# Gates by SiLU from PSUM, two bf16 copies on ScalarE, four transposes in the next first half, and another order of constants and weight casts

### Which function is being tuned?

```python
# per batch element: h is (8192, 1024)
h = layer_norm(x, ln_in_g, ln_in_b)
q, k, v, g_ret, x_lru, g_lru, m_ret, m_lru = split(h @ w_in)        # 512, 512, then 6 x 1024 columns
ret = chunk_retention(rotary(q), rotary(k), v)                      # 4 heads, chunks of 64, carried state
ret = head_group_norm(ret, ret_gn_g, ret_gn_b)
ret_branch = (silu(g_ret) * ret) @ w_ret_proj
xc = causal_depthwise_conv(x_lru, conv_w, conv_b)                   # 4 taps
r, i = sigmoid(xc @ w_a + b_a), sigmoid(xc @ w_x + b_x)             # block diagonal, 8 x 128
log_a = -8 * r * softplus(-lam)
hl = scan(exp(log_a), sqrt(-expm1(2 * log_a)) * (i * xc))           # h_t = a_t h_{t-1} + u_t
lru_branch = (silu(g_lru) * hl) @ w_lru_proj
merged = sigmoid(m_ret + b0) * ret_branch + sigmoid(m_lru + b1) * lru_branch
out = layer_norm(2 ** 0.25 * h + merged @ w_out, ln_out_g, ln_out_b)
```

### What does the change do?

The gates GL and G are made by one SiLU of ScalarE out of PSUM, and VectorE's multiplications for them are gone. The bf16 copies of the convolution (`xcb`) and of the retention state (`Sb`) go from VectorE to ScalarE. The items X 4 to 7 of a tile, with their `yn` and `ret`, go from the end of its second half into pass 0 of the next step's first half. Within a pass and a block, items are put in another order on every engine. At the start only four constants are waited for, the ring, the rotary tables and four more constants are loaded after the second pass of A, and of the weight casts only 0 to 3 are issued ahead, the others pass by pass in steps -2 and -1. Each cast is written as "p u f" (unit inside partition).

```diff
 def order_of_items(n, put):
             eput("MR", c0)
             dput("XL", c0)
-            eput("ML", c0)
+            if p == 0:
+                for c in range(4, 8):
+                    eput("X", c)
             dput("XL", c1)
-            eput("PR", c0)
             if p and isA:
                 put("TA", a, (p - 1) * 2)
                 put("TA", a, (p - 1) * 2 + 1)
-            eput("PL", c0)
+            eput("ML", c0)
             eput("MR", c1)
+            eput("ML", c1)
+            eput("PR", c0)
...
             dput("RA", c0)
             dput("RI", c0)
...
-            eput("ML", c1)
-            dput("GL", c0)
+            eput("PL", c0)
             dput("RA", c1)
             dput("RI", c1)
             eput("PR", c1)
+            dput("GL", c0)
             dput("GL", c1)
             eput("PL", c1)
...
-        for c in range(4, 8):
-            dput("X", c)
...
 def act_program(e):
+            def xcb_(t, c):
+                g = t * 8 + c
+                if g >= 2:
+                    e.wait_ge(p_RI, g - 1)
+                e.wait_ge(d_cv, 3 * g + 3)
+                e.copy(xcb[c % 2], xc[c % 2]).then_inc(a_xcb, 1)
...
-                e.activation(tgl[c % 2], pb[plan.bank[("GL", t, c)]][:], AF.Tanh, scale=0.5).then_inc(a_tgl, 1)
+                e.activation(tgl[c % 2], pb[plan.bank[("GL", t, c)]][:], AF.Silu).then_inc(a_tgl, 1)
...
+            def Sb_(t, r):
+                g = t * 8 + r
+                hp = r // NS
+                e.wait_ge(d_S, 2 * (g + 1))
+                e.wait_ge(p_O, g + 1)
+                e.copy(Sb[:, hp * 512:(hp + 1) * 512], S32[:, hp * 512:(hp + 1) * 512]).then_inc(a_Sb, 1)
...
-                e.activation(tg[c % 4], pb[plan.bank[("G", t, c)]][:], AF.Tanh, scale=0.5).then_inc(a_tg, 1)
+                e.activation(tg[c % 4], pb[plan.bank[("G", t, c)]][:], AF.Silu).then_inc(a_tg, 1)
...
                     if isD:
                         xl_(t, c0)
-                    if isE:
-                        tl_(m, c0)
+                    if isE and p == 0:
+                        yn_(m, 4)
+                        yn_(m, 5)
                     if isD:
                         xl_(t, c1)
+                    if isE and p == 0:
+                        yn_(m, 6)
+                        yn_(m, 7)
                     if p and isA:
                         hT_(a, 2 * p - 2)
                         hT_(a, 2 * p - 1)
                     if isE:
+                        tl_(m, c0)
+                    if isD:
+                        xcb_(t, c0)
+                    if isE:
                         tr_(m, c1)
-                    if isD:
+                        tl_(m, c1)
+                    if isD:
+                        xcb_(t, c1)
                         tai_(t, c0)
...
                         av_(t, c0)
-                        tgl_(t, c0)
                         tai_(t, c1)
                         av_(t, c1)
+                        tgl_(t, c0)
                         tgl_(t, c1)
                         sq_(t, c0)
                         sq_(t, c1)
...
                 qkT_(t, 1)
+                Sb_(t, 0)
+                xh_(t, 0)
                 qkT_(t, 2)
...
 def dve_program(e):
-            def xcb_(t, c):
...
-            def tgl_(t, c):
...
-            def tg_(t, c):
...
-                e.wait_ge(d_S, 2 * (g + 1))
-                e.tensor_copy(Sb[:, hp * 512:(hp + 1) * 512], S32[:, hp * 512:(hp + 1) * 512]).then_inc(d_Sb, 1)
...
+                    if isE:
+                        if b % 2:
+                            f1_(m, b // 2)
+                        elif b:
+                            f3_(m, b // 2 - 1)
+                    if isD:
+                        if b == 1:
+                            rot_(t, 6)
+                        gn_(t, b)
+                    if isE and b % 2:
+                        f2_(m, b // 2)
...
 def pool_program(e):
-            e.dma_start(out=wscr_d[0:4], in_=wpack_d[0:4]).then_inc(q_cast[0], 16)
+            def cast(j):
+                e.dma_start(out=wscr_d[4 * j:4 * j + 4].rearrange("u p f -> p u f"),
+                            in_=wpack_d[4 * j:4 * j + 4].rearrange("u p f -> p u f")).then_inc(q_cast[j], 16)
+            cast(0)
             e.dma_start(out=rgw[:].rearrange("p a b c -> p (a b c)"), in_=rgw_d).then_inc(q_rgw, 16)
-            for j in range(1, NG):
-                e.dma_start(out=wscr_d[4 * j:4 * j + 4], in_=wpack_d[4 * j:4 * j + 4]).then_inc(q_cast[j], 16)
-            e.dma_start(out=wout[:], in_=wout_d).then_inc(q_wout, 16)
+            cast(1)
+            cast(2)
+            cast(3)
...
+                    if m == -2:
+                        cast(4 + 2 * p)
+                        cast(5 + 2 * p)
+                    elif m == -1:
+                        if p < 3:
+                            cast(12 + 2 * p)
+                            cast(13 + 2 * p)
+                        else:
+                            e.dma_start(out=wout[:], in_=wout_d.rearrange("k p f -> p k f")).then_inc(q_wout, 16)
...
 def sp_program(e):
-            e.dma_start(out=maskT[:], in_=mask_d).then_inc(q_const, 16)
-            e.dma_start(out=small[:], in_=small_d).then_inc(q_const, 16)
-            e.dma_start(out=lnog[:], in_=lnv_d[2:3, :].partition_broadcast(128)).then_inc(q_const, 16)
-            e.dma_start(out=lnob[:], in_=lnv_d[3:4, :].partition_broadcast(128)).then_inc(q_const, 16)
-            for g in range(4):
-                load_rot(g)
...
+                    if k == 1:
+                        for unit in plan.first[:RING]:
+                            load_unit(unit)
+                        for r in range(4):
+                            load_rot(r)
+                        e.dma_start(out=maskT[:], in_=mask_d).then_inc(q_const2, 16)
+                        e.dma_start(out=small[:], in_=small_d).then_inc(q_const2, 16)
+                        e.dma_start(out=lnog[:], in_=lnv_d[2:3, :].partition_broadcast(128)).then_inc(q_const2, 16)
+                        e.dma_start(out=lnob[:], in_=lnv_d[3:4, :].partition_broadcast(128)).then_inc(q_const2, 16)
```

More of the change, by code:

```diff
@@ L25 @@
 NV = 12
-Q_HBA, Q_HBX, Q_HBM0, Q_HBM1, Q_NHSP, Q_QSP, Q_HGNG, Q_HGNB, Q_T0, Q_T1 = range(10)
-NQ = 10
+Q_HBA, Q_HBX, Q_HBM0, Q_HBM1, Q_NHSP, Q_QSP, Q_T0, Q_T1 = range(8)
+NQ = 8
 UNITS_OF = {
@@ L72, in order_of_items @@
                 put("TA", a, (p - 1) * 2 + 1)
-            eput("PL", c0)
+            eput("ML", c0)
             eput("MR", c1)
+            eput("ML", c1)
+            eput("PR", c0)
+            if p and isA:
+                put("loadx", a, p - 1)
             dput("RA", c0)
             dput("RI", c0)
-            if p and isA:
-                put("loadx", a, p - 1)
-            eput("ML", c1)
-            dput("GL", c0)
+            eput("PL", c0)
             dput("RA", c1)
@@ L307, in build_program @@
             "p_TA p_QK p_V p_T p_S p_K p_O p_G p_X p_XL p_GL p_RA p_RI p_MR p_ML p_PR p_PL p_F")
[L309 to L315, removed]
+        a_lam, a_hT, a_v, a_qkT, a_Sb, a_xh, a_tg, a_yn, a_xl, a_xc, a_xcb, a_tgl, a_ta, a_ti, a_av, a_t2, a_sq, a_tr, a_tl = sems(
+            "a_lam a_hT a_v a_qkT a_Sb a_xh a_tg a_yn a_xl a_xc a_xcb a_tgl a_ta a_ti a_av a_t2 a_sq a_tr a_tl")
+        d_init, d_dq, d_st, d_mv, d_lve, d_h1, d_h2, d_rot, d_sT, d_S, d_gst, d_gmv, d_gv = sems(
+            "d_init d_dq d_st d_mv d_lve d_h1 d_h2 d_rot d_sT d_S d_gst d_gmv d_gv")
+        d_cv, d_ti, d_ta, d_scan, d_tr, d_tl, d_f1, d_fst, d_fmv, d_fve, d_f2, d_f3 = sems(
+            "d_cv d_ti d_ta d_scan d_tr d_tl d_f1 d_fst d_fmv d_fve d_f2 d_f3")
         g_init, g_lrs, g_rot, g_grs, g_gs, g_ret, g_xl0, g_hist, g_u, g_carry, g_lru, g_mrg, g_frs = sems(
             "g_init g_lrs g_rot g_grs g_gs g_ret g_xl0 g_hist g_u g_carry g_lru g_mrg g_frs")
-        q_const, q_rgw, q_wout = sems("q_const q_rgw q_wout")
+        q_const, q_const2, q_rgw, q_wout = sems("q_const q_const2 q_rgw q_wout")
         q_x = sems("q_x0 q_x1")
@@ L351, in bank_left @@
                 elif k == "G":
-                    e.wait_ge(d_tg, g)
+                    e.wait_ge(a_tg, g)
                 elif k == "X":
@@ L545, in tai_ @@
                 if g == 0:
-                    e.wait_ge(d_dq, 13)
+                    e.wait_ge(d_dq, 11)
                 if c >= 2:
@@ L647, in act_program @@
                 qkT_(t, 1)
+                Sb_(t, 0)
+                xh_(t, 0)
                 qkT_(t, 2)
-                xh_(t, 0)
                 v_(t, 4)
+                Sb_(t, 1)
+                xh_(t, 1)
                 v_(t, 5)
@@ L653, in act_program @@
                 v_(t, 6)
-                xh_(t, 1)
+                Sb_(t, 2)
+                xh_(t, 2)
                 v_(t, 7)
                 qkT_(t, 4)
-                xh_(t, 2)
                 tg_(t, 0)
+                Sb_(t, 3)
+                xh_(t, 3)
                 tg_(t, 1)
                 qkT_(t, 5)
-                xh_(t, 3)
```

(106 more changed lines are left out.)

97 lines of the change are left out of this document (20 added, 77 removed).

### What does the profiler show before the change?

How to read it: one execution, slowest core, us unless ns; L and a number is a source line. 1 busy time by engine, 2 the same in 40 slices (tenths; PEclk the granted TensorE clock), 3 DMA queues, 4 the chain that set the end, 5 groups by cost and what they waited for, 6 DMA issues and landing times.

```text
span 3064.0 us, 51011 instructions; the slowest of 8 cores (3058.5 to 3064.0 us)
## 1 busy us (share of the span) xinstructions
PE 2590.0 (85%) x13056; PEld 1276.8 (42%) x13056; DVE 2334.7 (76%) x3983; ACT 1495.4 (49%) x2306; POOL 1389.5 (45%) x1437
## 2 busy tenths in 40 slices
PE   0015999999989899998989899998989899998987
PEld 0002444444444444444444444444444444444443
DVE  0027788788878789787888889787878878797773
ACT  0005564645556364545546364645647364645531
POOL 1004454554535454554535454554535445554531
PEclk9997999999999999999999999999999999999998
DMA  9984465564546455464646455464645556454443
GB/s 131 116 142 137 144 190 170 152 197 144 189 146 198 149 183 183 146 193 146 200 138 193 159 176 191 136 194 145 204 138 190 171 151 205 139 178 145 152 131 100
DMA packets 223766, 497.09 MB, mean 162 GB/s; under 512 B 25280, under 2 KB 25408, under 8 KB 222784
## 3 DMA queue, kind: packets, MB, share of 16 engines
q1 hardware_dynamic: 222336, 472.34, 49.1%
q0 software_dynamic: 1152, 21.50, 5.9%
HBM read 448.12 MB, written 85.98 MB: 174 GB/s over the span
## 4 chain that ended last, share of the span: by engine, by line
PE 40%; DVE 26%; issue 20%; another core or an unknown queue 6%; POOL 4%; ACT 2%; DMA 1%; DVEq 1%; POOLq 0%; ACTq 0%; SPq 0%
PE pb L391 19%; PE pb L411 12%; DVE wkA L734 7%; PE pb L490 4%; POOL wkB L1023 3%; DVE ob L844 2%; PE pb L457 2%; DVE fst L847 1%; DVE fst L848 1%; DVE wkB L753 1%; DVE xa L717 1%; DVE wkA L741 1%; PE pb L469 1%; DVE xa L724 1%
## 5 line engine op out<-in xcount | busy, mean ns | idle before, releaser
L391 PE MATMUL pb<-hT,ring 128*128 128x512 bf16 x5120 | 1185.6, 384 | 24.5 <-DVE sTm L798 16.6
L391 PEld LDWEIGHTS pb<-hT,ring 128*128 128x128 bf16 x5120 | 502.5, 99 | 616.0 <-issue 57.2
L734 DVE SCALAR_TENSOR_TENSOR wkA<-wkA,vecs_sb 128x512 f32<-128x512 f32 x384 | 348.8, 908 | 256.2 <-ACT wkA L531 221.5
L411 PE MATMUL pb<-ring,hT 128*128 128x512 bf16 x2048 | 469.8, 380 | 19.7 <-DVE sTm L798 18.8
L1038 POOL TENSOR_TENSOR mrg<-wkC 128x512 bf16<-128x512 f32 x128 | 210.1, 1642 | 548.6 <-DVE wkC L773 548.6
L411 PEld LDWEIGHTS pb<-ring,hT 128*128 128x128 bf16 x2048 | 197.6, 98 | 229.6 <-issue 24.4
L1043 POOL TENSOR_TENSOR qk<-wkA 128x512 bf16<-128x512 f32 x128 | 217.2, 1697 | 111.0 <-DVE wkA L793 111.0
L402 PE MATMUL pb<-identf,xa 128*128 128x128 f32 x512 | 70.1, 282 | 220.8 <-DVE xa L724 220.8
L1051 POOL TENSOR_TENSOR grs<-gve,mhalf 128x2 f32<-128x2 f32 x128 | 89.4, 698 | 361.8 <-DVE gng L832 361.8
L391 PE MATMUL pb<-lruT,ring 128*128 128x512 bf16 x1024 | 241.9, 379 | 0.0
L391 PE MATMUL pb<-retT,ring 128*128 128x512 bf16 x1024 | 241.8, 379 | 0.0
(11 more groups left out here) (100 smaller groups left out, 4408.9 us busy)
## 6 DMA issues: line engine op xcount, KB each, us to landing
ring<-wscr SPq DMA_DIRECT2D x1152, 256.0 KB, 3.0
xa<-x SPq DMA_DIRECT2D x64, 512.0 KB, 4.0
rot<-rot SPq DMA_DIRECT2D x128, 256.0 KB, 3.6
hscr<-xa SPq DMA_DIRECT2D x64, 512.0 KB, 4.3
ob<-hscr SPq DMA_DIRECT2D x64, 512.0 KB, 4.1
out<-ob SPq DMA_DIRECT2D x64, 512.0 KB, 3.8
wscr<-wpack POOLq DMA_DIRECT2D x18, 1024.0 KB, 105.2
wout_sb<-wout POOLq DMA_DIRECT2D x1, 2048.0 KB, 194.8
```

The source lines that it names most:

```text
L391: o = e.matmul(b[:], w[0][:, kc * 128:(kc + 1) * 128], rhs(kc), start=kc == 0, stop=kc == 7)
L411: o = e.matmul(b[:], hT[t % 3][:, kc, s * 128:(s + 1) * 128], w[kc // 2][:, (kc % 2) * 512:(kc % 2) * 512 + 512], start=kc == 0, stop=kc == 7)
L734: e.scalar_tensor_tensor(xc[c % 2], xl[c % 2][:, tap:tap + 512], vecs[:, vi, c:c + 1], xc[c % 2], ALU.mult, ALU.add).then_inc(d_cv, 1)
```

### How long did it take before?

| what | before |
|---|---|
| device time, three runs | 3066.34 us median (3064.56 to 3202.53) |
| device time of the profiled execution | 3065.86 us |
| span of its slowest core (all: 3058.5 to 3064.0) | 3064.0 us |
| granted TensorE clock, mean of each core | 0.976 to 0.977 |
| busy: TensorE, VectorE, ScalarE, GpSimd | 2590.0, 2334.7, 1495.4, 1389.5 us |
| chain that ended last, shares | TensorE 40%, VectorE 26%, issue 20%, another core or an unknown queue 6%, GpSimd 4%, ScalarE 2% |
| software DMA queue (casts, `rgw`, `wout`) | 1152 packets, 21.50 MB, 5.9% of 16 engines |

### Faster or slower?

Faster: a run takes 1.3% less time than it did.

| what | before | after |
|---|---|---|
| device time, undisturbed runs | 3064.56 to 3066.34 us | 3025.57 and 3027.11 us |
| ratio to before, 95% interval | | 0.9872 (0.9843 to 0.99) |
| device time of the profiled execution | 3065.86 us | 3025.57 us |
| span of its slowest core | 3064.0 us | 3023.6 us |
| granted TensorE clock, mean of each core | 0.976 to 0.977 | 0.958 to 0.962 |

The kernel is 1.3% faster, some 40 us; forecast were 195.

What follows compares the result with a forecast made beforehand. The start-up wait for constants and, in steady steps, TensorE, nearly the bound, were taken to matter: 3066 - 130 (start) - 65 (steady steps) = 2871 us, 8 times in 10 between 2795 and 2965.

Steps and rivals of the forecast that it cites:

- the start's term: Kernel start: waiting for fewer constants, with later casts landing during steps -2 and -1, wins about 130 us.
- the steady term: Steady steps: 60 us from retention transposes plus 25 from LRU gate matmuls, less 20 for new waits, wins 65 us.
- the casts come late and the steady gain fails: Fallback case for the whole kernel: even with both failures, the time stays under 2970 us.
- The wait for the eighth constant: Kernel start: nothing computes until it lands, TensorE starts at 190 us; the change brings the first transpose to 55 to 70.
- the rest has the steps -2 and -1 to land in: Start: casts 0 to 3, about a fifth of the queue's work, suffice for D's first pass; the others land later.
- The last retention transposes' wait: Steady steps: TensorE's 67.8 us wait for ScalarE's `xhat` gets matmuls ahead of it; 60 us counted as won.
- The wait of the LRU gate matmuls for the bf16 copy: TensorE's 73.0 us wait for VectorE's copy, part of it in the first steps; 25 us counted as won.
- The new waits: Steady steps: 20 us deducted, as ScalarE gets two more copies per pass or block and perhaps table loads.
- Perhaps SiLU's own table loads: Possible extra ScalarE work in steady steps, set against ScalarE being busy only 45 of 66 and 32 of 81 us.
- TensorE's busy time does not change: Whole kernel: TensorE's work stays the same, so much less than 2790 us is out of reach.
- The way to a slower kernel: ScalarE in the state's chain: eight blocks per step wait 1.6 us longer, 16 steps lose 205; about 3140 us.

### Why was the prediction wrong?

The change was forecast to win 195 us, from 3066 to 2871, in a range of 2795 to 2965. It won 40, to 3026. The direction was right, the size was not: the start's term was less than half of what was forecast, and the steady term had the wrong sign. The prediction also said that if the casts come late and the steady gain fails, the time stays under 2970 us. Both happened, and it was 3026.

**The main cause of the measured gain** is the start: put alone into the kernel before, the new order of constants and casts wins 59 us (3005.1 for 3064.25). All the rest of the change, put alone, loses 30 us (3094.1), because three passes of a first half got 5.0 us longer and the rest of the step only about 4 shorter.

**The start was to win 130 us.** The wait for the eighth constant was read rightly: TensorE began at 27 us instead of 190, earlier than the 55 to 70 forecast. The step that failed is "the rest has the steps -2 and -1 to land in": fourteen of the eighteen casts of the weights, now issued beside the first tiles' work, were put at no cost. The casts moved from before the work into the same time as the work, and there they hold it up. The DMA engines were 96% busy until 244 us, two thirds of their time between 84 and 244 us belonged to the casts' queue, and the loads and stores of the two first steps stood among casts: a store of h took 11 to 37 us to land, and the next x tile has to wait for it. So a lead of 163 us at the first transpose was one of 70 us at the first QK matmul and of 52 at the next tile's. (From the first transpose to the first QK matmul it was 124 us before, 217 after.) With casts 4 to 17 cut to an eighth, the kernel took 2945.3 us, the first QK matmul came at 173 us, and the lead at the second tile was 134 us: the forecast 130 are about what the start would win if these casts cost next to nothing. Cutting only the stores to one row won some 20 us, and they still took up to 37 us to land. The sum took the whole wait off and put nothing in for the casts, which had cost the work nothing before only because no work ran beside them.

**The steady steps were to win 65 us and lost about one microsecond each** (174.1 for 173.2 us). Point by point:

- The last retention transposes' wait was to give back 60 of 67.8 us. It gave 41 (26.7 left), a size only.
- The wait of the LRU gate matmuls for the bf16 copy was to give back 25 of 73.0 us. It rose to 139.1 us, in twelve steady steps from 31.3 to 78.5. This is the second step that failed. The copy's move itself is not to blame: with it back on VectorE, the rest as changed, the kernel took 3098.3 us, 72 more, and the wait was 180.9 us. Without SiLU's loads the wait of the twelve steps was 55.3 us, so they are half of its growth.
- The new waits were put at 20 us; those for the state's copy and for `retT` are 55 us (32.0 and 23.1). Waits for VectorE's masked scores, of which the prediction said nothing, fell from 67.0 to 11.9 us.
- "Perhaps SiLU's own table loads" were named and let pass, because ScalarE was busy only 45 of 66 us in three passes of the first half. That share was the wrong evidence. In the first half ScalarE is one link of a loop. Behind the gate matmuls it makes the gates' tanh and exponentials, SiLU, the square roots, a merge gate and the start of the next channels' convolution, in this order; then come the scan's input and the convolution's taps on VectorE and GpSimd, the bf16 copy and the next gate matmuls. What counts is the loop's length, and a load of 1.28 us was put into it once per pass. With tanh in SiLU's place and the product left out, 79 loads fewer, the kernel took 2972.25 us, 54 us less than with SiLU; a pass took 24.2 for 25.1 us, a step 170.6 for 174.1. **SiLU's table loads are the larger part of why the work taken off VectorE won nothing:** with the half clock that came along they are 3.3 of the 5.0 us that three passes lost. The other 1.7 us are not explained. VectorE's convolution taps got slower in the new order, with and without the loads (1.12 us each for 0.91 before), and lie in the same loop; that they are the rest was not tried.
- "TensorE's busy time does not change" was true of the work and nearly of the time: 160.9 us a step before, 161.2 after. Both hold some half clock (1.2 for 2.4 GHz), which the sum left out: without SiLU's loads the granted clock was 1.00 and the busy time 158.6 us. But little of it set the pace. A stretch of half clock cost TensorE 1.7 us and its pass 0.8, since the next wait was 0.9 shorter; the passes without one were 25.1 us long all the same.

The way to a slower kernel that the prediction named, ScalarE in the retention state's chain, is there but small: TensorE waited 32.0 us in 16 waits for the state's copy, not 205.

The run without SiLU's loads keeps the product out. How much of the 54 us a kernel with tanh and the product elsewhere would keep was not tried.

### What carries over to other kernels?

Work moved off a start-up wait must be looked up again in the time into which it moves: transfers that overlapped with nothing will now overlap with the first tiles, and small transfers on which the order depends land as late as the large ones let them. Before a function of ScalarE is exchanged, see which function runs before and after it in the same loop: a table load of 1.3 us there costs per pass, however idle the engine is on average. And do not read a cause off sums of busy time and waits: here the sums put most of the gain of a shorter loop down to TensorE's clock, and the lengths of single passes, with and without a slow stretch, show that the loop had set them.

### What did the runs show of the hardware?

- In the steady steps, waits of TensorE of about 2.5 us in front of the gate matmuls were followed at times by half speed (8 matmuls in 3.56 us after a wait of 2.46) and at times not (1.89 us after 2.48). Where they were 1.5 us the granted clock was 1.00 with the same work. What decides between the first two was not found. The Trainium skill, "TensorE: Matmul & The Clock Gate", section "Why this matters for your kernels", warns of idle gaps between bursts of matmuls, but of longer ones than these; here half clock came sooner, and the measurement decides.
- A store of one row, 4 KB, took up to 37 us to land while casts from DRAM to DRAM kept the DMA engines busy at 96% and more.
- VectorE's instructions with both tensors in SBUF got slower with the new order. The convolution tap took 908 ns at the mean before and 1119 after (912 with the start of the change alone), the input gate's multiplication 688 and 1092. The multiplications that read PSUM stayed: 678 and 682 ns for that of the merge gate. So the taps alone took back 76 us of the busy time that had been taken off VectorE. From VectorE's groups after, two of the first kind and one of the second:

```profile
L763 DVE SCALAR_TENSOR_TENSOR wkA<-wkA,vecs_sb 128x512 f32<-128x512 f32 x384 | 424.8, 1119 | 314.4 <-ACT wkA L533 307.7
...
L767 DVE SCALAR_TENSOR_TENSOR wkB<-wkB,wkA 128x512 f32<-128x512 f32 x128 | 139.7, 1092 | 32.0 <-ACT wkB L566 32.0
...
L785 DVE SCALAR_TENSOR_TENSOR wkC<-wkC,pb 128x512 f32<-128x512 f32 x128 | 87.2, 682 | 43.4 <-PE pb L393 41.5 <-issue 0.4
```

  The Trainium skill, "GPSIMD Engine Reference", section "1. Specifications", says that GpSimd shares its SBUF interface with VectorE, in contention with VectorE's instructions that have two SBUF inputs. These rows agree with it; no run here took GpSimd's work away to show it.
